# Two decoder stacks on one core: layers written out, four expert units loaded outside the ring, sparse attention changes joined

### What does this kernel compute?

```python
def nsa_attention(...):           # odd layer, per block of queries and head
    pc = masked_softmax(sc, ...)  # 15 compressed keys
    ps = masked_softmax(ss, ...)  # selected blocks
    pw = masked_softmax(sw, ...)  # window
    return gb[:, 0, ..., None] * oc + gb[:, 1, ..., None] * osel + gb[:, 2, ..., None] * ow

def expert_choice_moe(h, w_router, w1, w3, w2):   # 16 experts, 32 tokens each
    aff = jax.nn.softmax(jnp.einsum('bsd,de->bse', h, w_router), axis=-1)
    vals, idx = lax.top_k(aff.transpose(0, 2, 1), cap)
    xg = h[bidx, idx]
    h1 = jnp.einsum('becd,edf->becf', xg, w1)
    h3 = jnp.einsum('becd,edf->becf', xg, w3)
    out = jnp.einsum('becf,efd->becd', jax.nn.silu(h1) * h3, w2) * vals[..., None]
    return jnp.zeros_like(h).at[bidx, idx].add(out)

def second_block(x, p, ...):
    for i in range(2):
        ...                       # neighbourhood and latent attention, gated, merged
        x = x + merged @ w_out[i]
        x = x + expert_choice_moe(rmsnorm_2(x, norm_moe[i]), w_router[i], moe_w1[i], moe_w3[i], moe_w2[i])
        ple_gate = jax.nn.sigmoid(rmsnorm_2(x, norm_ple[i]) @ ple_gate_w[i])
        x = x + ple_gate * (p[i] @ ple_w[i])
    return rmsnorm_2(x, norm_final)
```

### What does the change do?

It joins several edits. The loop over the two layers is written out on every engine, and the first batch of experts in each layer stands ahead of the loop over the other three. In this first batch the second halves of both up matrices of the first two experts, four units of 2 MB, are loaded to buffers of the attention part that are no longer read (`spare_at`); the small buffers of the expert stage move elsewhere. The first three may start once the merged attention output is done, the fourth after `rankT`, the transposes of the router's ranks. In the sparse attention TensorE's order becomes `NS` of the next head, then `NT`, and VectorE scales the first block of queries and the compressed scores, which GpSimd scaled before. The first two weight units of each layer (`EARLY`) are split at the end of the stage before, on ScalarE and VectorE. The last gain row is loaded after the last expert.

```diff
-PLE_AT, PER_LAYER = slots_of(PLE_UNITS, _n + NE * MOE_UNITS)
+SPARES = 4
+PLE_AT, PER_LAYER = slots_of(PLE_UNITS, _n + NE * MOE_UNITS - 2 * SPARES)
-HEADS = [("naq", 0), ("naq", 1), ("pg", 0), ("pg", 1)]
+HEADS = [("pg", 0), ("pg", 1)]
+EARLY = [("naq", 0), ("naq", 1)]
...
+ODD_PLAN[-2:-2] = [("split", *u) for u in EARLY]
...
+ODD_PE = list(ODD)
+for _h in range(NH - 1):
+    _k = ODD_PE.index(("NT", _h))
+    assert ODD_PE[_k + 1] == ("NS", _h + 1)
+    ODD_PE[_k:_k + 2] = [("NS", _h + 1), ("NT", _h)]
...
+NEXT_PLAN = list(PLE_PLAN)
+for _u, _i in zip(EARLY, (2, 3)):
+    NEXT_PLAN.insert(NEXT_PLAN.index(("proj", "pg", _i)), ("split", *_u))
...
+        spare_at = [G_at + 8 * T + 4 * D * i for i in range(SPARES - 1)] + [uT_at]
...
         @block.sync
-            with sp.Fori(0, LAYERS) as l:
-                w.enter(l, PER_LAYER)
+            for l in range(LAYERS):
...
+                def spare(i, m, row):
+                    if i == SPARES - 1:
+                        sp.wait_ge(rankT, l + 1)
+                    elif i == 0:
+                        sp.wait_ge(merged, 4 * (l + 1))
+                    src = flat(m)[row:row + 4 * P, :].rearrange("(p r) c -> p (r c)", r=4)
+                    sp.dma_start(view(spare_at[i], P, 4 * D), src).then_inc(spare_in[i], 16)
+
+                def expert(row, q=None):
+                    for up, m in enumerate(("moe_w1_2", "moe_w3_2")):
+                        deep(a[m], row, 4)
+                        if q in (0, 1):
+                            spare(2 * q + up, a[m], row + 512)
+                        else:
+                            deep(a[m], row + 512, 4)
+                    for i in range(4):
+                        deep(a["moe_w2_2"], row + 256 * i, 2)
+
+                for q in range(BATCH):
+                    expert((l * NE + q) * D, q)
+                with sp.Fori(0, NE // BATCH - 1) as b:
...
-            sp.wait_ge(x_ready, 4 * (2 + LAYERS))
+            sp.wait_ge(x_acc, 4 * LAYERS)
...
         @block.tensor
+            class Spare(Unit):
+
+                def __init__(s, l, i):
+                    pe.wait_ge(spare_in[i], 16 * (l + 1))
+                    s.words, s.first, s.step = view(spare_at[i], P, 4, D), True, Unit.before
+                    Unit.before = 0
...
-                pe.wait_ge(n_probs, h + 1)
+                pe.wait_ge(n_early, h + 1)
                 if h >= 1:
                     pe.wait_ge(n_pT, 3 * h)
-                for br in range(2):
-                    for t in range(TT):
+                for t in range(TT):
+                    if t == 1:
+                        pe.wait_ge(n_probs, h + 1)
+                    for br in range(2):
                         ins = tr(banks[5][:, br * T + t * P:br * T + (t + 1) * P], strided(
...
-                                U = Unit(double=True)
+                                spare = isinstance(b, int) and q < 2 and part == 1
+                                U = Spare(l, 2 * q + up) if spare else Unit(double=True)
...
+                batch(0)
+                with pe.Fori(0, NE // BATCH - 1) as b:
+                    w.enter(b, BATCH * MOE_UNITS)
+                    batch(b + 1)
+                    w.leave(NE // BATCH - 1)
...
         @block.scalar
-                split(l, *HEADS[0])
                 norm_in(l, 0, x)
-                split(l, *HEADS[1])
...
         @block.vector
+                        fac, p0 = nfac[:, h % 2], strided(base, P, (T, 2), (1, P))
+                        V.tensor_tensor(p0, p0, fac[:, 0, 1:3].unsqueeze(2).broadcast_to([P, 2, P]), ALU.mult)
+                        done(dve, V.tensor_tensor(cs_, cs_, fac[:, :, 0].unsqueeze(2).broadcast_to([P, 2, NCMP]), ALU.mult),
+                             n_early, h + 1)
...
         @block.gpsimd
-                        for t in range(TT):
-                            s_ = strided(base + t * S_W, P, (T, 2), (1, P * (t + 1)))
-                            g.tensor_tensor(s_, s_, fac[:, t, 1:3].unsqueeze(2).broadcast_to([P, 2, P * (t + 1)]), ALU.mult)
-                        s_ = strided(base + 2 * T, P, (S_W, 2), (1, NCMP))
-                        g.tensor_tensor(s_, s_, fac[:, :, 0].unsqueeze(2).broadcast_to([P, 2, NCMP]),
+                        s_ = strided(base + S_W, P, (T, 2), (1, T))
+                        g.tensor_tensor(s_, s_, fac[:, 1, 1:3].unsqueeze(2).broadcast_to([P, 2, T]),
                                         ALU.mult).then_inc(n_probs, 1)
```

More of the change, by code:

```diff
@@ L287, in with_splits @@
         name, i = (plan[k] + (0,))[1:3]
-        if name in SPLIT and (name, i) not in HEADS:
+        if name in SPLIT and (name, i) not in HEADS + EARLY:
             high = at[(name, i)] + 1
@@ L450, in build @@
         rp_at = take(4 * 128)
-        rw = view(take(128), P, KC, NE)
+        rw_at = take(128)
+        rw = view(rw_at, P, KC, NE)
         gm = view(take(KC), P, KC)
@@ L454, in build @@
         b_S, b_pT = view(u_at, P, 2, TT, T), view(u_at + 1024, P, 2, TT, T)
[L456 to L463, removed]
+        xg = view(th_at, P, KC, BATCH, CAP)
+        comb = view(G_at, P, T)
+        prep = view(G_at + 256, P, TT, 4, CAP)
+        onehot = view(G_at + 512, P, TT, BATCH, CAP)
+        mth, ma, mb, hT = (view(G_at + 768 + 256 * i, P, 256) for i in range(4))
+        aff, affh, idxT = (view(G_at + 1792 + 32 * i, P, TT, NE) for i in range(3))
+        rt = view(G_at + 1888, P, 12)
+        spare_at = [G_at + 8 * T + 4 * D * i for i in range(SPARES - 1)] + [uT_at]
+        after_spare = G_at + 8 * T + 4 * D * (SPARES - 1)
+        assert after_spare + 3072 <= rw_at
+        ob = view(after_spare + 2560, P, 512)
         tk_at = uT_at + KC * T
@@ L466, in build @@
         m8 = view(tk_at + 1280, NE, 8)
-        pwb = view(B_at + 2048, P, TT, D)
-        pT = view(B_at + 1536, P, TT, T)
+        pwb = view(after_spare + 512, P, TT, D)
+        pT = view(after_spare, P, TT, T)
         grow = view(arena, P, P)
@@ L484, in build @@
         uTh_ready = sem("uT_high")
+        spare_in = [sem(f"spare_in{i}") for i in range(SPARES)]
         units_in = [sem(f"unit_in{s}") for s in range(RING)]
@@ L495, in build @@
             sem(n) for n in ("probs_ready", "pT_psum", "pT_ready", "pv_done", "pv_read"))
-        n_sc, n_read, n_max, n_exp, n_fac, n_probs, n_tp, n_pT, n_pv, n_y = (
-            sem("nsa_" + n) for n in ("scores", "scores_read", "max", "exp", "factor", "probs", "pT_psum", "pT", "pv", "y"))
+        n_sc, n_read, n_max, n_exp, n_fac, n_probs, n_early, n_tp, n_pT, n_pv, n_y = (
+            sem("nsa_" + n) for n in ("scores", "scores_read", "max", "exp", "factor", "probs", "probs_early", "pT_psum",
+                                      "pT", "pv", "y"))
         qkT_psum, qkT_ready = sem("qkT_psum"), sem("qkT_ready")
@@ L554, in slot_at @@
                 return n % RING, n // RING + 1, n - RING + 2 if n >= RING else None
-            n = FIRST_SLOTS + LAYER_AT[unit] + second
-            return n % RING, n // RING + 1 + l * (PER_LAYER // RING), n - RING + 2 + l * PER_LAYER
+            n = FIRST_SLOTS + LAYER_AT[unit] + second + l * PER_LAYER
+            return n % RING, n // RING + 1, n - RING + 2
         def split_at(l, unit):
@@ L711, in _ @@
                         tall_l(a["w_out_2"], l, D, 0, D, OUT_ROWS[2][unit[2]][0], 256)
-                with sp.Fori(0, NE // BATCH) as b:
+                def spare(i, m, row):
[17 more added lines that the diff above has]
+                with sp.Fori(0, NE // BATCH - 1) as b:
                     w.enter(b, BATCH * MOE_UNITS)
                     for q in range(BATCH):
[L715 to L721, removed]
+                        expert((l * NE + BATCH + q) * D + b * (BATCH * D))
+                    w.leave(NE // BATCH - 1)
                 for name, i in PLE_UNITS:
                     tall_l(a["ple_gate_w_2"], l, D, 256 * i, 256, split=True)
-                w.leave(LAYERS)
-            sp.wait_ge(x_ready, 4 * (2 + LAYERS))
+            sp.wait_ge(x_acc, 4 * LAYERS)
             g = a["norm_final_2"]
@@ L772, in mark, with at @@
                     return ins
+            class Spare(Unit):
[3 more added lines that the diff above has]
+                    Unit.before = 0
+                def at(s, rows, *dims):
+                    return s.words
             unit = [None]
@@ L842, in project @@
                     unit[0] = Unit(l, (name, i) if name in SPLIT else None)
-                    if l is not None and (name, i) == ("naq", 0):
-                        unit[0].step = 2
                 if not isinstance(n, int) or n > 1:
@@ L1018, in out_proj @@
                     U = Unit()
-                    if j == 1 and i == n - 1:
-                        U.step = 0
                     if j == 1 and i >= 2:
@@ L1038, in _ @@
             tr(banks[3][:, P:P + 64], perow).then_inc(setup_psum, 1)
-            for j, plan in enumerate((EVEN, ODD)):
+            for j, plan in enumerate((EVEN, ODD_PE)):
                 kind = "eo"[j]
```

(51 more changed lines are left out.)

### Where does the old version spend its time?

One profiled execution on the slowest core, in us unless ns is written; L12 is line 12 of the kernel. 1 busy time (PEld: TensorE's weight loads), 2 busy tenths in 40 slices (PEclk: granted clock), 3 DMA queues, 4 the chain that ended last, 5 costly groups with the idle time before them and its releaser, 6 DMA issues. The chain is left out here.

```text
span 2158.4 us, 30608 instructions
## 1 busy us (share of the span) xinstructions
PE 1731.5 (80%) x12608; PEld 1215.0 (56%) x12608; DVE 512.3 (24%) x804; ACT 435.4 (20%) x832; POOL 208.9 (10%) x198
## 2 busy tenths in 40 slices
PE   7999999888979999857675755799998675756756
PEld 6998489878468775523232322798756232322325
DVE  2643034444044432100000001444322000000004
ACT  3431033444033320000000002333401000000003
POOL 0013000122041010000000001411100000000002
PEclk9999999999999999799888888899998888988888
DMA  8458329324234524699999999444435999999993
GB/s 275 144 159 234 98 97 310 123 83 152 78 94 124 172 79 176 273 425 428 425 426 426 425 427 403 136 134 131 146 117 206 425 425 426 428 426 426 426 424 113
DMA packets 173164, 563.53 MB, mean 261 GB/s; under 512 B 12745, under 2 KB 127327, under 8 KB 140172
## 3 DMA queue, kind: packets, MB, share of 16 engines
q1 hardware_dynamic: 165168, 552.05, 66.6%
q10 hardware_dynamic: 7900, 10.13, 1.5%
HBM read 561.08 MB, written 5.23 MB: 262 GB/s over the span
## 5 line engine op out<-in xcount | busy, mean ns | idle before, releaser
L1274 PE MATMUL bank<-ring,big 128*32 128x256 f32 x4096 | 300.0, 446 | 201.0 <-DMA ring<-in_moe_w 201.0
L803 PE MATMUL bank<-big_r,ring_r 128*128 128x256 f32 (+1 forms) x2880 | 359.7, 286 | 2.7 <-DVE big_r L1633 1.4
L803 PEld LDWEIGHTS bank<-big_r,ring_r 128*128 128x128 f32 (+1 forms) x2880 | 351.2, 188 | 4.6 <-issue 4.3
L1274 PEld LDWEIGHTS bank<-ring,big 128*32 128x32 f32 x4096 | 157.3, 124 | 348.9 <-issue 304.0
L1645 DVE TENSOR_TENSOR ring_r<-ring,ring_r 128x2048 fp32r<-128x2048 f32 (+1 forms) x82 | 179.5, 2196 | 174.3 <-ACT ring_r L1353 173.9
L1371 ACT ACTIVATE big<-bank 128x512 f32<-128x512 f32 (+2 forms) x186 | 88.4, 490 | 575.3 <-PE bank L778 369.1
L1295 PE MATMUL bank<-ring,big 128*32 128x512 f32 x1024 | 137.9, 634 | 74.6 <-DMA ring<-in_moe_w 57.7
L778 PE MATMUL bank<-big 128*128 128x128 f32 (+5 forms) x634 | 113.9, 314 | 91.2 <-ACT big L1342 35.1
L1027 PE MATMUL bank<-ring,big 128*128 128x512 f32 (+1 forms) x416 | 179.8, 593 | 4.9 <-DVE big L1716 3.1
L803 PE MATMUL bank<-ring_r,big_r 128*128 128x256 f32 (+3 forms) x1440 | 180.8, 286 | 2.3 <-POOL ring_r L2052 2.3
L803 PEld LDWEIGHTS bank<-ring_r,big_r 128*128 128x128 f32 x1440 | 177.8, 198 | 4.2 <-DVE big_r L1633 3.1
(11 more groups left out here) (175 smaller groups left out, 1317.1 us busy)
## 6 DMA issues: line engine op xcount, KB each, us to landing
ring<-in_moe_w SPq DMA_DIRECT2D x128, 2048.0 KB, 23.6
ring<-in_moe_w SPq DMA_DIRECT2D x128, 1024.0 KB, 25.0
ring<-in_w_in SPq DMA_DIRECT2D x30, 1024.0 KB, 5.3
ring<-in_od_w_in SPq DMA_DIRECT2D x22, 1024.0 KB, 5.7
ring<-in_ev_w_in SPq DMA_DIRECT2D x11, 1024.0 KB, 11.4
ring<-in_ev_w_in SPq DMA_DIRECT2D x12, 768.0 KB, 4.6
ring<-in_od_cmp_w SPq DMA_DIRECT2D x8, 1024.0 KB, 8.9
ring<-in_od_w_out SPq DMA_DIRECT2D x8, 1024.0 KB, 6.1
```

The costliest lines, as they stand in the source:

```text
L803: ins = unit[0].mark(mm(dst, lhsT, rhs, start=start and n == 0, stop=stop and n == len(terms) - 1))
L1274: ins = mm(banks[5 + up][32 * j:32 * j + 32, 0:256], xg[:, k, q, :], wv[:, r, 256 * j:256 * (j + 1)], start=k == 0, stop=k == KC - 1)
```

### How fast was the old version?

| | us |
|---|---|
| median of three runs (lowest, highest) | 2158.71 (2158.61, 2162.73) |
| profiled execution, its own time | 2160.15 |
| span of the profile | 2158.4 |
| busy: TensorE, VectorE, ScalarE, GpSimd | 1731.5, 512.3, 435.4, 208.9 |

### What was predicted before the run?

The prediction took TensorE's order of work to bound the sparse attention and the weight stream the experts: 2158.7 - 19.0 - 29.6 - 1 = 2109 us, between 2097 and 2122; faster by over 0.2% with 0.95.

### Did it help?

Change in run time: -2.6%.

The changed kernel takes 2103.63 us (median of 4 runs, 2101.77 to 2106.56) beside 2160.72 us for the kernel before on the same chip; the ratio is 0.9737, 95% interval [0.9718, 0.9756]. The span of the profile, from the first to the last instruction, is 2100.2 us, 58.2 less than before.

The account below looks back on a forecast made before the run.

Parts of the forecast that it names:

- The sparse attention loses its waits, 19.0 us: In the sparse attention, TensorE's nine waits for GpSimd's scaling of the probabilities, 19.0 us in all, nearly all go.
- The next head's scores, about 2 us, cover the usual hold: In the sparse attention, about 2 us of TensorE score work ahead of each head's transposes exceeds the usual hold.
- The experts are bound by the weight stream, and idle DMA time ahead of them carries bytes: Experts stream weights at 425 and 422 GB/s; ahead, at 218 and 120 GB/s, buffers outside the ring let expert bytes load.
- Three units outside the ring, 6.29 MB, 14.8 us a layer: Ahead of the experts, three loads of 2.10 MB count, not four: 14.8 us a layer at 425 GB/s, 29.6 in two.
- 1 us for the splits and the loops: Splitting the next layer's first weights beside other waits, with the loops written out, saves 1 us.
- Longer code as the way to a slower kernel: Written-out code holds TensorE some twenty-five times by 2.2 us, giving about 2164 us; chance of a slower kernel 0.03.

### Why was the prediction right in its total, and wrong in the size of its terms?

The prediction was 2109 us, faster; measured were 2103.6 us, or 57 us less than before. The main cause has the two parts that were forecast: TensorE no longer waits for the scaling on GpSimd in the sparse attention, and more expert weights lie in SBUF when the experts begin, since units are also loaded outside the ring. Undoing the new sparse attention alone gave 2133.0 us, 29.3 more than the changed kernel, and undoing the loads outside the ring alone 2127.4 us, 23.7 more. That the total came within 6 us is in part luck, as the errors of the terms cancelled: in the two traces the sparse attention gave 9.5 us more than forecast, the expert stages 7.8 less (21.8 for 29.6), and the rest 7 more.

- *The sparse attention loses its waits, 19.0 us.* The mechanism held: the waits for GpSimd fell from 19.0 us to none. The term was too small. The stage went from 146.3 to 117.8 us, 28.5 less, because TensorE is idle 18.2 us less and also busy 10.3 us less for the same matmuls: its granted clock was 0.94 in the mean before and 1.00 after. The step that failed is to leave the projections and scores at the durations that they had between waits. With only this stage put back, 18.9 us of waits and the clock of 0.94 came back together, and 28.1 us with them. What decides whether a wait leads to a drop was not found: heads with the same wait of 1.92 us ran partly at 1.00 and partly at 0.88.
- *The next head's scores, about 2 us, cover the usual hold.* The prediction credited the new order and the shared scaling together. Either alone does nearly all: the stage took 120.3 us with the order alone and 119.1 with the shared scaling alone, so their gains can't be added up. The reason given for the order was too short: from start to start the scores fill 1.7 us, less than the 1.92 us that TensorE waited. That the order alone suffices goes with a second effect: the transposes, moved ahead of the projection, also give GpSimd time, and in the heads read it began the scaling 0.3 to 0.6 us before the product with the values, instead of 0.2 us after it. (GpSimd's part of a head is three operations in the kernel before, two of which share a row of the timeline.)
- *The experts are bound by the weight stream, and idle DMA time ahead of them carries bytes.* Right: the rate in the stage was 424 GB/s after and 425 before, and with the loads outside the ring taken out the last weights came into use 451.6 and 451.4 us after the experts began, as before (450.7 and 451.6).
- *Three units outside the ring, 6.29 MB, 14.8 us a layer.* The order of the loads was foreseen, and the fourth unit indeed waited behind a ring unit until the experts began. But the term counted the new bytes and not the difference to the kernel before. In the trace of the kernel before, 11 of the 12 slots of 1 MB have landed when the experts begin (the last at 877.1 us, the experts at 884.7), since the next unit takes one slot. In the changed one the next unit of the ring takes two, so that 10 slots and the three units of 2 MB are ready (the last at 852.5 us, the experts at 854.9). That is 5 MB (5.24 million bytes) more, 12.3 us at 425 GB/s; the last weights came into use 12.0 and 11.8 us earlier than with the loads outside the ring taken out. With the fourth unit issued ahead of the ring unit that it stood behind, 2.10 million bytes more are worth 4.9 us by the same sum, 4.7 us were measured in each layer, and the kernel took 2092.6 us.
- *1 us for the splits and the loops.* This term was too small as well: net the rest of the trace is about 8 us shorter. It is a sum of both signs: 5.5 us less after the first layer's experts, 3.4 less in the routers, 1.8 less at the first layer's start, but 5.3 us more in the attention of the two layers. The kernel before with the layers written out alone took 2163.5 us against 2162.5 (ratio 1.0002 [0.9988, 1.0015]), so writing out is not the source of the net gain. In its trace the stretch after the first layer's experts is 3.8 us shorter, but the attention of the two layers is 5.3 us longer together, as in the changed kernel. The early splits were not run alone, and how much of the rest is theirs stays open.
- *Longer code as the way to a slower kernel.* It did not come: written out alone, the kernel was neither slower nor faster, with the same ratio of 1.0002.

### What carries over to other kernels?

Where a stage is bound by its weight stream, count the bytes that lie ready at its start in both kernels, by the rule that frees the slots, and look in the queue of loads for one that waits only because it stands behind another: exchanging two loads brought 11 us more here (2103.6 to 2092.6). A short wait that recurs in every head can cost more than its own length, as the matmuls behind it may run at the lower clock: 19.0 us of waits went here and 28.5 us were gained; read the granted clock of the stage and not only the waits. Two ways around one wait are not two gains.

### What did the runs show of the hardware?

TensorE's wait for GpSimd in the sparse attention was not a matter of GpSimd's amount of work alone. In the kernel before, GpSimd's smallest operation (30 values a partition) took 2.28 us while VectorE subtracted the high part of a weight from the weight, both in SBUF, and ended 0.09 us after VectorE's. Six heads later, with no such subtraction at the time, the same operation took 0.24 us and TensorE did not wait. The nine heads in which TensorE waited are the nine in which it took 2.28 or 2.29 us. With TensorE's new order alone it still took as long in nine heads, but TensorE waited in the first alone: there the contention was hidden and not removed. The timeline of the kernel before at both places:

```profile
446.71 2.43 DVE L1645 TENSOR_TENSOR ring_r<-ring,ring_r 128x2048 fp32r<-128x2048 f32 x1 [1.41 <-ACT ring_r L1353]
446.95 2.28 POOL L2095 TENSOR_TENSOR big<-big 128x30 f32<-128x30 f32 x1
...
527.84 0.24 POOL L2095 TENSOR_TENSOR big<-big 128x30 f32<-128x30 f32 x1
```

After the change it is the other way round: VectorE's operation on 30 values takes 1.03 us and ends at 446.38, 0.05 us after GpSimd's of 1.28 us (445.05 to 446.33). Each engine's short operation seems to wait for the other's long one to end. The Trainium skill, page "SBUF — State Buffer", section "Who interferes with whom", says that a VectorE instruction with two inputs in SBUF contends with a GpSimd instruction that reads SBUF, and that the order of issue decides which of two blocks the other. These rows agree: in both cases the operation that started later, by 0.24 and 0.30 us, is the one drawn out.

The lower clock shows right behind a wait, but not behind every one. In the kernel before, two neighbouring heads with waits of 1.93 and 1.92 us have a granted clock of 1.00 and of 0.88; the same four matmuls of the scores behind the wait take 1.11 us in the first and 2.05 in the second:

```profile
450.80 1.11 PE L1158 MATMUL bank<-big 128*128 128x256 f32 x4
...
464.16 2.05 PE L1158 MATMUL bank<-big 128*128 128x256 f32 x4
```

In the attention of both layers a stretch of 15 us ran at a granted clock of 0.77 after the change and at 1.00 before, though TensorE is busy 12.16 us of it after and 12.13 before; about this stretch lie the 2.7 us by which each layer's attention became longer. TensorE waits there for about as long in both kernels, 2.09 us before and 2.16 after. The timeline at this place, of the kernel before and then of the one after, has the same matmuls at 1.08 us and at up to 1.97:

```profile
805.10 1.08 PE L958 MATMUL bank<-big 128*64 128x256 f32 x4 [2.09 <-ACT big L1371]
...
807.45 1.08 PE L958 MATMUL bank<-big 128*64 128x256 f32 x4 [0.69 <-ACT big L1371]
```

```profile
773.62 1.59 PE L996 MATMUL bank<-big 128*64 128x256 f32 x4 [2.16 <-ACT big L1412]
...
776.94 1.97 PE L996 MATMUL bank<-big 128*64 128x256 f32 x4 [0.69 <-ACT big L1412]
```

What sets the drop off stays open.
